# Indexer dots: two heads on the two row halves of the array, and their place among the small work of one job

**Profiler page.** The page is one execution under the profiler, slowest core; times in us unless marked ns, Lnnn a source line. Parts: engine busy times, 40 slices in busy tenths (PEclk is TensorE's granted clock), DMA queues, the critical chain, the costliest instruction groups (busy, mean ns, idle before and its releaser), DMA issues.

```text
span 599.1 us, 12132 instructions
## 1 busy us (share of the span) xinstructions
PE 569.2 (95%) x4478; PEld 466.7 (78%) x4478; DVE 401.7 (67%) x931; ACT 277.7 (46%) x606; POOL 150.9 (25%) x196
## 2 busy tenths in 40 slices
PE   4999999988999999999999999999999999999995
PEld 1488675765675887786776669998999999998785
DVE  0456115968879656887866667878676787857964
ACT  6233235142322435765666654536636354533443
POOL 1216550360350347553653440000000000000230
PEclk9889999999999999999999999999999999999999
DMA  9982632322442385000301307040524325084003
GB/s 314 385 318 67 257 115 93 100 83 70 150 105 86 126 229 163 2 1 28 116 2 37 107 1 212 1 123 19 168 45 142 71 77 136 3 301 162 1 22 130
DMA packets 52427, 68.40 MB, mean 114 GB/s; under 512 B 5089, under 2 KB 34969, under 8 KB 52208
## 3 DMA queue, kind: packets, MB, share of 16 engines
q1 hardware_dynamic: 49600, 56.59, 31.3%
q10 hardware_dynamic: 1952, 6.60, 3.1%
q0 software_dynamic: 816, 4.43, 1.8%
HBM read 63.02 MB, written 6.66 MB: 116 GB/s over the span
## 4 chain that ended last, share of the span: by engine, by line
PE 50%; DVE 13%; ACT 3%; issue 2%; DMA 1%; POOL 1%; DVEq 0%; ACTq 0%; POOLq 0%
PE psum L1265 8%; PE psum L1326 7%; PE psum L1586 5%; PE psum L1554 5%; PE psum L1509 5%; PE psum L1045 4%; PE psum L1047 3%; PE psum L1046 3%; DVE tab L2476 2%; PE psum L1424 2%; DVE w_lo L2151 2%; DVE w_lo L2155 1%; PE psum L1179 1%; PE psum L1630 1%; DVE w_lo L2161 1%
## 5 line engine op out<-in xcount | busy, mean ns | idle before, releaser
L1045 PE MATMUL psum<-w_hi,hT_hi 128*128 128x512 f32 (+3 forms) x192 | 69.0, 360 | 1.4 <-POOL w_lo L955 1.0
L955 POOL TENSOR_TENSOR w_lo<-stage,w_hi 128x1024 fp32r<-128x1024 f32 (+2 forms) x22 | 44.2, 2009 | 103.1 <-ACT w_hi L1732 103.1
L1047 PE MATMUL psum<-w_lo,hT_hi 128*128 128x512 f32 (+3 forms) x192 | 66.8, 348 | 0.0
L1046 PE MATMUL psum<-w_hi,hT_lo 128*128 128x512 f32 (+3 forms) x192 | 66.7, 347 | 0.0
L1732 ACT ACTIVATE w_hi<-stage 128x1024 fp32r<-128x1024 f32 (+2 forms) x36 | 34.9, 969 | 65.9 <-PE psum L1047 34.5
L1036 POOL TENSOR_TENSOR y<-y,final_g 128x512 f32<-128x512 f32 (+1 forms) x5 | 7.8, 1580 | 208.3 <-ACT merged L2028 208.3
L1905 ACT ACTIVATE prob<-psum,softmax_stats 128x384 f32<-128x384 f32 (+2 forms) x96 | 49.3, 527 | 7.9 <-DVE softmax_stats L2353 7.7
L1045 PEld LDWEIGHTS psum<-w_hi,hT_hi 128*128 128x128 f32 x192 | 36.6, 191 | 10.5 <-issue 3.3
L1016 POOL TENSOR_SCALAR prob<-prob,softmax_stats,gates 128x384 f32<-128x384 f32 (+2 forms) x64 | 38.5, 616 | 24.3 <-DVE softmax_stats L2400 24.3
L2353 DVE CUSTOM_DVE_ANT_0 psum<-psum,tab 128x128 f32<-128x128 f32 (+5 forms) x78 | 34.5, 489 | 12.0 <-PE psum L1509 8.0
L1047 PEld LDWEIGHTS psum<-w_lo,hT_hi 128*128 128x128 f32 x192 | 36.7, 191 | 4.3
(11 more groups left out here) (394 smaller groups left out, 1524.1 us busy)
## 6 DMA issues: line engine op xcount, KB each, us to landing
stage<-in_w_in SPq DMA_DIRECT2D x10, 1024.0 KB, 6.0
stage<-in_w_ada SPq DMA_DIRECT2D x8, 1024.0 KB, 10.0
stage<-in_w_in SPq DMA_DIRECT2D x8, 512.0 KB, 6.5
tab<-in_w_in SPq DMA_DIRECT2D x4, 1024.0 KB, 5.2
staging<-in_x_prompt ACTq DMA_DIRECT2D x4, 512.0 KB, 5.7
cached<-in_cache_nsa_kv SPq DMA_DIRECT2D x32, 64.0 KB, 2.3
stage<-in_cache_nsa_kv SPq DMA_DIRECT2D x16, 128.0 KB, 2.3
stage<-in_state_nsa_win_kv SPq DMA_DIRECT2D x2, 1024.0 KB, 6.5
```

Source lines behind the costliest of these rows:

```text
L955: last = pool.tensor_tensor(dst, src, hi.bitcast(F32), ALU.subtract)
L1045: mm(out, left[0], right[0], start=first, stop=False, skip_group_check=True)
L1046: mm(out, left[1], right[0], start=False, stop=False, skip_group_check=True)
L1047: return mm(out, left[0], right[1], start=False, stop=last, skip_group_check=True)
```

**Starting point.**

- median of 3 runs: 602.04 us
- profiled execution, its own time: 600.86 us
- span of its profile: 599.1 us
- PE busy: 569.2 us (95%)
- PE weight loads (PEld): 466.7 us (78%)
- DVE busy: 401.7 us (67%)
- ACT busy: 277.7 us (46%)
- GpSimd (POOL) busy: 150.9 us (25%)
- share of the chain that ended last on PE / DVE / ACT: 50% / 13% / 3%
- the aux work of job 2, the changed list, on PE: from 90.37 to 105.28 us

**Task.**

```python
# IDX_HEADS = 4, IDX_DIM = 64, SEQ = 512
dots = jnp.einsum('bthd,bsd->bths', idx_q, idx_k).astype(jnp.float32) * (IDX_DIM ** -0.5)
score = jnp.einsum('bths,bth->bts', jax.nn.relu(dots), idx_w.astype(jnp.float32)) * (IDX_HEADS ** -0.5)
score = jnp.where(causal[None], score, NEG)
_, sel = lax.top_k(score, topk)
```

**Change tried.** Each dot contracts over its head's 64 rows alone, instead of 128 rows half of which meet zeros; two heads that follow each other use the two row halves of the array. The zeroing of `kzi` goes. The list of job 2 is reordered: dots were all behind the transposes, and now stand in pairs between them.

```diff
-    for kind, n, e in (("cmpT", 0, "v"), ("cmpT", 1, "a"), ("k", SLC, "a"), ("kn", SLC, "v"), ("ikT", 0, "a"),
-                       ("ikT", 1, "v")):
+    def dots(t, h):
+        add(2, "dots", (t, h), "a")
+        add(2, "dots", (t, h + 1), "a")
+
+    dots(1, 0)
+    add(2, "cmpT", 0, "v")
+    dots(1, 2)
+    add(2, "cmpT", 1, "a")
+    dots(2, 0)
+    add(2, "k", SLC, "a")
+    dots(2, 2)
+    for kind, n, e in (("kn", SLC, "v"), ("ikT", 0, "a"), ("ikT", 1, "v")):
         add(2, kind, n, e)
-    for t in (1, 2, 3):
-        for h in range(4):
-            add(2, "dots", (t, h), "a")
-            if (t, h) == (1, 1):
-                add(2, "sdots", 0, "a")
+    dots(3, 0)
+    add(2, "sdots", 0, "a")
+    dots(3, 2)
     add(2, "ssum", 0, "v")
...
-            pool.memset(kzi[:, :, :], 0.0)
...
-                        last = mm(out[:, 0:P * (t + 1)], qTi[:, h // 2, P * t:P * t + P],
-                                  kzi[:, h % 2, 0:P * (t + 1)], start=True, stop=True)
+                        half = slice(HD * (h % 2), HD * (h % 2) + HD)
+                        last = mm(out[:, 0:P * (t + 1)], qTi[half, h // 2, P * t:P * t + P],
+                                  kzi[half, h % 2, 0:P * (t + 1)], start=True, stop=True)
```

**Effect.** Slower: a run takes 1.3% more time than it did.

The changed kernel took 609.70 us (median of 4 runs, 608.51 to 609.82) beside 601.41 us for the kernel before: a ratio of 1.0134 with a 95% interval of 1.0107 to 1.0161, 1.3% slower. The profiled execution took 609.78 us with a span of 608.0 us, 8.9 us more than before; the mean granted TensorE clock went from 0.993 to 0.980 of full speed. Busy times hardly moved (PE 571.9 us after 569.2, VectorE 401.3 after 401.7, ScalarE 277.7 both times), and a matmul at the lower clock counts as busy for longer: time was added by waiting and by the clock, not by work.

A forecast was written before the change was run, and what follows sets the result against it. TensorE was taken to bound job 2's list: dots falling from 8.2 to 5.4 us plus the filled wait gave 3.8 us, cut to 2 to 3 us by ScalarE and VectorE, mostly reaching the end: 599.5 us, range 597.5 to 601.9.

The forecast's parts named there:

- TensorE would end the list 2 to 3 us sooner: Job 2's small work, 14.91 us before: expected to end 2 to 3 us sooner, paced by ScalarE and VectorE instead of TensorE.
- The early wait of 1.02 us: Start of job 2's list: TensorE's 1.02 us wait for a VectorE copy was to be filled by dots.
- The sum for ScalarE's last ReLU: Job 2's list: start at 91.0 us, twelve ReLUs of 8.6 us, some 3 us other work; end near 103.5 us.
- The pairing works: Job 2's dots: two 512-column dots on row halves take 1.13 us instead of 1.7, a ratio of about 0.65.
- the 2.8 us forecast for the dots alone: Job 2's list: TensorE's time for the dots was to fall from 8.2 to 5.4 us.
- VectorE is released as much earlier: Stages after job 2's list: TensorE busy nearly throughout, VectorE freed as early, so most of 2 to 3 us reaches the end.
- The other side: Job 2's list: in-order ScalarE and VectorE stall each pair, later key transposes delay cache loads; about 603 us; chance of slower 0.06.

**Why the prediction was wrong.**

The prediction was 599.5 us, in 597.5 to 601.9; measured were 609.7. The main cause of the measured outcome is the new order of job 2's list of small work, not the row halves: with the order alone, and dots on all rows, the kernel was 1.5% slower, with the row halves alone 0.4%. The new order moves the transposes of the cached indexer keys behind eight dots. SyncE may issue 16 transfers of cached pages only after these transposes, and the weights of the next job stand behind the pages in the same queue; TensorE can begin that job only when the weights have arrived and ScalarE and GpSimd have split them into a high and a low part. The page transfers began 8.06 us later (103.20 instead of 95.14 us), TensorE began the next job 7.84 us later (132.86 instead of 125.02 us), and after the 5.67 us of idling before it, it began at half its clock, which cost 1.57 us more. With the change's own TensorE program but the weights issued ahead of the pages, the loss fell from 1.34% to 0.77%; with the cached keys' transposes back at the front it was 0.66%. So about half of the loss goes when this chain is mended. What is left then is in part the list itself, which had become longer under the cover of the late weights, and in part not located.

*TensorE would end the list 2 to 3 us sooner, paced by ScalarE and VectorE.* Wrong by size and sign: 18.46 us instead of 14.91. The early wait of 1.02 us was to be filled by dots. But entries share three banks in turn and two engines evacuate them in order: the second compression transpose needs the bank of the first, whose copy (1.73 us on VectorE) now stands behind two weighted sums, and TensorE waited 1.87 us there. With the order alone, at full clock and on all rows, the list took 16.96 us, so the order itself costs 2 us in the list. The rest goes with the clock, which fell to 0.50 among the half-row dots: the same TensorE program took 16.48 us for the list at a mean clock of 0.90 when the weights were issued first, and 18.46 us at 0.72 in the change. (The sum for ScalarE's last ReLU, 91.0 + 8.6 + 3, is 102.6 us and not the 103.5 us that were given; measured were 109.62 us.)

*The pairing works, the gain is limited by ScalarE and VectorE.* Right on both counts. Two dots of 512 columns took 1.20 us on the row halves and 1.98 us on all rows, at the same place of the list and at full clock; forecast were 1.13 and 1.7 us. With the row halves alone the list nevertheless became only 0.76 us shorter, 14.15 us, against the 2.8 us forecast for the dots alone; the last ReLUs there still came every 0.8 us or so, released by VectorE's sums. The Trainium skill, "TensorEngine Tiling (Array Packing)", section "PSUM Bottleneck", says that tiling speeds up TensorE but not the evacuation of PSUM; these runs agree, with the 0.76 us.

*VectorE is released as much earlier, so most of the gain should reach the end.* This is the step that failed. It took TensorE's being busy nearly throughout for proof that nothing else bound the following job, and left the path of that job's weights out. The trace of before had the counter-evidence: a wait of 1.56 us at 123.46 us for the split weights. The weights were already the limit there, so ending the list sooner could gain nothing, and starting their chain later had to cost. With row halves alone exactly this was seen: 0.76 us gained in the list, the wait grown from 1.56 to 2.61 us, and 0.41% slower, because the clock fell behind that wait and the next work took 8.23 us instead of 6.70. With the weights then issued ahead of the pages the kernel was level with before (0.9992, 0.9970 to 1.0014): VectorE's reading of the tiles was the next limit, less than 1 us away.

*The other side: later key transposes delay the cache loads, about 603 us.* The mechanism was named, but priced at 1 us over the 602.04 us known then. The loss measured was 8.3 us, with TensorE going on 7.84 us later behind this delay. The prediction stopped at the pages; it did not ask what stood behind them in the queue, nor that 16 issues take 20.5 us.

What stays open: with the delay of the load mended, the change is still 0.7% (3.6 us) slower. From the start of the list to the start of the next job's list its two variants took 42.83 and 42.61 us where before took 41.35; their lists are 1.57 and 1.32 us longer. That is less than half of the 3.6 us, and the rest is not located. In one variant slower runs show a lower mean clock (606.60 us at 0.980 against 601.62 us at 0.992), but how the clock falls among the dots was not taken apart, and the new order was not run on all rows with the weights first, so what of the 0.7% is the order's and what the half-row dots' is not shown.

**What to carry to other kernels.**

A list entry's place is also the place of what its end releases: before moving one, look up who waits for it, transfers above all, and what else stands behind those in the same in-order queue. A short wait at an engine that is 95% busy marks a chain that is already the limit; work saved ahead of it comes back as a longer wait, and an idle TensorE may pay once more through its clock. An engine freed early gains only up to the next limit, so compare all chains that meet there.

**What the runs showed of the hardware.**

- Two dots of 512 columns over 64 rows each, on the two row halves of the array, took 1.20 us; over 128 rows they took 1.98 us, both at a granted clock of 1.00.
- The clock's fall after waits: a wait of 1.56 us of TensorE left it at 1.00; behind 2.61 us the next work took 8.23 us, behind 5.67 us 8.27 us and behind 5.05 us 9.44 us, where 6.70 us are needed at full clock. The Trainium skill, "TensorE: Matmul & The Clock Gate", section "What's actually happening", says that the clock has two levels, 1.2 and 2.4 GHz, and falls to the lower one when the array is idle; the trace agrees, with 0.50 granted in such a wait.
- Among the list's dots the clock fell only where a wait of 1.87 us and half-row dots came together (the change and both of its variants). With full-row dots and a wait of 1.78 us, and with half-row dots and a wait of 1.02 us, it stayed at 1.00. Which property of the half-row dots matters, the runs don't tell. For one and the same TensorE program the spell lasted from about 95 to 106 us in one profile (the list starting at 90.56) and from about 97 to 100 us in another (starting at 91.70). Each of these readings is from one profile.
- SyncE took 20.5 to 20.8 us to issue 16 transfers of 64 KB, about 1.28 us each, in every kernel, while the DMA engines of the changed kernel were busy for 26% of the window after the list. The issuing, not the bytes, held the weights back.
